# Head outputs scaled by their root and gated in one operation per head, in a hybrid attention layer

**Trace summary.** The page is one execution under the profiler, slowest core; times in us unless marked ns, Lnnn a source line. Parts: engine busy times, 40 slices in busy tenths (PEclk is TensorE's granted clock), DMA queues, the critical chain, the costliest instruction groups (busy, mean ns, idle before and its releaser), DMA issues.

```text
span 317.2 us, 5045 instructions; the slowest of 8 cores (310.7 to 317.2 us)
## 1 busy us (share of the span) xinstructions
PE 229.6 (72%) x1629; PEld 116.7 (37%) x1629; DVE 166.6 (53%) x295; ACT 134.5 (42%) x223; POOL 90.2 (28%) x115
## 2 busy tenths in 40 slices
PE   0033118639998999997987899989898688689820
PEld 0012114306445454543443445345444434354400
DVE  0015051364458233745689687485881616756563
ACT  1123020562555145544671353726646805952411
POOL 8400022000000102433367732813750311430312
PEclk9999999956999999998997999999998959959995
DMA  5999999999940094800290095767809903401403
GB/s 81 211 212 163 138 153 233 158 239 250 192 67 0 0 121 55 124 35 35 23 171 7 35 109 158 81 88 205 129 0 122 143 3 91 176 3 66 177 23 133
DMA packets 26526, 35.00 MB, mean 110 GB/s; under 512 B 4671, under 2 KB 20994, under 8 KB 26500
## 3 DMA queue, kind: packets, MB, share of 16 engines
q0 software_dynamic: 20832, 21.52, 47.2%
q1 hardware_dynamic: 5668, 13.15, 13.0%
HBM read 46.22 MB, written 5.77 MB: 164 GB/s over the span
## 4 chain that ended last, share of the span: by engine, by line
PE 44%; DMA 19%; DVE 14%; issue 8%; ACT 7%; POOL 6%; another core or an unknown queue 1%; DVEq 0%; ACTq 0%; POOLq 0%
PE psb L520 43%; DMA arena<-wlr 13%; DMA arena<-wout 6%; DVE arena L981 3%; PE psb L768 1%; DVE arena L1254 1%; POOL arena L1281 1%; DVE arena L1136 1%; POOL arena L1338 1%; DVE arena L1249 1%; POOL arena L1328 1%; ACT arena L808 1%; POOL arena L1315 1%; ACT arena L886 1%
## 5 line engine op out<-in xcount | busy, mean ns | idle before, releaser
L520 PE MATMUL psb<-arena 128*128 128x512 bf16 (+8 forms) x1373 | 212.3, 311 | 70.6 <-ACT arena L808 23.8
L520 PEld LDWEIGHTS psb<-arena 128*128 128x128 bf16 (+3 forms) x1373 | 101.0, 102 | 175.5 <-issue 108.0
L950 ACT ACTIVATE arena<-psb 128x1024 bf16<-128x1024 f32 x32 | 32.4, 1032 | 19.2 <-PE psb L520 19.1
L768 PE MATMUL psb<-arena 128*128 128x129 bf16 x256 | 21.9, 234 | 4.6 <-ACT arena L950 2.7
L1272 POOL DMA_DIRECT2D arena<-win x6 | 5.4, 914 | 67.3 <-PE psb L520 67.3
L1308 POOL TENSOR_TENSOR arena<-arena 128x512 bf16<-128x512 f32 (+1 forms) x12 | 13.7, 1157 | 26.4 <-DVE arena L1091 26.4
L981 DVE TENSOR_TENSOR arena<-arena 128x512 f32<-128x512 f32 x24 | 14.7, 685 | 11.7 <-ACT arena L817 11.7
L768 PEld LDWEIGHTS psb<-arena 128*128 128x128 bf16 x256 | 16.2, 103 | 12.2 <-issue 12.2
L1328 POOL TENSOR_TENSOR arena<-arena 128x512 f32<-128x512 f32 x12 | 16.1, 1348 | 14.2 <-DVE arena L1110 14.2
L824 ACT ACTIVATE arena<-arena 128x512 bf16<-128x512 f32 x15 | 10.9, 801 | 17.0 <-DVE arena L995 15.6
L975 DVE TENSOR_TENSOR arena<-arena 128x1024 bf16<-128x1024 f32 x3 | 3.7, 1218 | 25.7 <-DMA arena<-xT 25.7
(11 more groups left out here) (108 smaller groups left out, 229.1 us busy)
## 6 DMA issues: line engine op xcount, KB each, us to landing
arena<-win POOLq DMA_DIRECT2D x7, 1024.0 KB, 40.4
arena<-wmod POOLq DMA_DIRECT2D x6, 1024.0 KB, 20.8
arena<-xT POOLq DMA_DIRECT2D x4, 1024.0 KB, 39.6
arena<-xtm SPq DMA_DIRECT2D x6, 512.0 KB, 3.7
arena<-xT SPq DMA_DIRECT2D x2, 1024.0 KB, 15.4
arena<-wout POOLq DMA_DIRECT2D x2, 1024.0 KB, 15.7
yp<-arena SPq DMA_DIRECT2D x4, 512.0 KB, 2.7
ndk<-arena SPq DMA_DIRECT2D x4, 256.0 KB, 2.9
```

What stands on the lines that cost most here:

```text
L520: return nc.tensor.matmul(out, lhsT=lhsT, rhs=rhs, start=start, stop=stop)
L768: ins = nc.tensor.matmul(psb(it, qb)[:, m * 129:(m + 1) * 129], lhsT=es_[:, m, i * 256 + qb * 128:i * 256 + (qb + 1) * 128], rhs=vap, star ...
L950: a.activation(out=E[n % 4], in_=psb2(it), func=AF.Exp, scale=SCALE_ATT).then_inc(EV[it][0], 1)
```

**Old kernel.**

| what | value |
|---|---|
| median of 3 runs (lowest to highest) | 315.31 us (314.64 to 316.05) |
| profiled execution, its own time | 318.25 us |
| its span on the slowest core (all cores) | 317.2 us (310.7 to 317.2) |
| TensorE matmul busy | 229.6 us, 72% of the span |
| VectorE busy | 166.6 us, 53%, 295 instructions |
| ScalarE busy | 134.5 us, 42% |
| GpSimd busy | 90.2 us, 28% |
| chain that ended last | PE 44%, DMA 19%, DVE 14%, issue 8%, ACT 7%, POOL 6% |

**Reference program.**

```python
def rmsnorm(x, gain):
    x32 = x.astype(jnp.float32)
    y = x32 * lax.rsqrt(jnp.mean(x32 * x32, axis=-1, keepdims=True) + EPS)
    return (y * gain.astype(jnp.float32)).astype(x.dtype)

def merge_heads(o_gla, o_diff, gate, gla_gain, diff_gain, lam_init, w_out_l):
    bsz, n = gate.shape[0], gate.shape[1]
    og = rmsnorm(o_gla.astype(gate.dtype), gla_gain).reshape(bsz, n, GLA_WIDTH)
    od = (rmsnorm(o_diff, diff_gain) * (1.0 - lam_init)).reshape(bsz, n, DIFF_WIDTH)
    o = jnp.concatenate([og, od], axis=-1) * jax.nn.silu(gate)
    return jnp.einsum('blm,md->bld', o, w_out_l)
```

**Modification.** The two operations over all heads of a post are replaced by one `scalar_tensor_tensor` per head, `(output * root) * gate`, straight into `ogb`; the intermediate `on1` is gone. The wait for the transpose that last read `ogb` moves ahead of the post's first operation. One increment, at the last head's operation, now says both that the input has been read and that `ogb` is written; before, the first operation gave the one (`EV`) and the second the other (`ogb`).

```diff
-        on1 = [t.take([128, 4, 128], F32) for _ in range(2)]
...
-                    P.wait_ge(sem("ogb"), n + 1)
+                    P.wait_ge(*EV[("hp",) + it[1:]])
...
                     V.wait_ge(sem("rsh"), n + 1)
+                    if n >= 2:
+                        V.wait_ge(*MM[("ot",) + POSTS[n - 2]])
+
                     if T == "s":
                         V.wait_ge(sem("od"), NTH[("ap", 2, half)])
-                        ins = v.tensor_tensor(out=on1[i][:, 0:2, :], in0=od[2][:, :, half, :], in1=rsh[i][:, 0:2].unsqueeze(2).to_broadcast([128, 2, 128]), op=ALU.mult)
-                    elif half == 0:
...
-                        ins = v.tensor_tensor(out=ov, in0=pv, in1=rv.unsqueeze(3).to_broadcast([128, 2, 2, 128]), op=ALU.mult)
-                    else:
-                        V.wait_ge(sem("od"), NTH[("ap", T // 2, 3)])
-                        ins = v.tensor_tensor(out=on1[i], in0=od[T // 2][:, T % 2], in1=rsh[i].unsqueeze(2).to_broadcast([128, 4, 128]), op=ALU.mult)
-                    ins.then_inc(EV[it][0], 1)
-                    V.wait_ge(*EV[it])
-                    if n >= 2:
-                        V.wait_ge(*MM[("ot",) + POSTS[n - 2]])
-                    if T == "s":
                         V.wait_ge(sem("G"), 12)
-                        v.tensor_tensor(out=ogb[i][:, 0:256].rearrange("p (t v) -> p t v", t=2), in0=on1[i][:, 0:2, :],
-                                        in1=Gt[:, 4:6, 512 + half * 128:640 + half * 128], op=ALU.mult).then_inc(sem("ogb"), 1)
+                        heads = [(t_, od[2][:, t_, half, :], Gt[:, 4 + t_, 512 + half * 128:640 + half * 128]) for t_ in range(2)]
                     else:
                         V.wait_ge(sem("G"), NTH[("G", half, T)])
-                        v.tensor_tensor(out=ogb[i], in0=on1[i].rearrange("p h v -> p (h v)"), in1=Gt[:, T, half * 512:(half + 1) * 512],
-                                        op=ALU.mult).then_inc(sem("ogb"), 1)
+                        if half == 0:
+
+                            V.wait_ge(sem("hsq"), PNO[(T | 1, 0)] + 1)
+                            o_ = [psb(("go", T // 2), h % 2)[:, (T % 2 * 2 + h // 2) * 128:(T % 2 * 2 + h // 2 + 1) * 128] for h in range(4)]
+                        else:
+                            V.wait_ge(sem("od"), NTH[("ap", T // 2, 3)])
+                            o_ = [od[T // 2][:, T % 2, h, :] for h in range(4)]
+                        heads = [(h, o_[h], Gt[:, T, half * 512 + h * 128:half * 512 + (h + 1) * 128]) for h in range(4)]
+                    for h, oh, gh in heads:
+                        ins = v.scalar_tensor_tensor(out=ogb[i][:, h * 128:(h + 1) * 128], in0=oh, scalar=rsh[i][:, h:h + 1], in1=gh,
+                                                     op0=ALU.mult, op1=ALU.mult)
+                    ins.then_inc(EV[it][0], 1)
```

More of the change, by code:

```diff
@@ L1193, in dve @@
                     V.wait_ge(sem("rsh"), n + 1)
-                    if T == "s":
-                        V.wait_ge(sem("od"), NTH[("ap", 2, half)])
-                        ins = v.tensor_tensor(out=on1[i][:, 0:2, :], in0=od[2][:, :, half, :], in1=rsh[i][:, 0:2].unsqueeze(2).to_broadcast([128, 2, 128]), op=ALU.mult)
-                    elif half == 0:
[L1199 to L1202, removed]
-                        ins = v.tensor_tensor(out=ov, in0=pv, in1=rv.unsqueeze(3).to_broadcast([128, 2, 2, 128]), op=ALU.mult)
-                    else:
-                        V.wait_ge(sem("od"), NTH[("ap", T // 2, 3)])
-                        ins = v.tensor_tensor(out=on1[i], in0=od[T // 2][:, T % 2], in1=rsh[i].unsqueeze(2).to_broadcast([128, 4, 128]), op=ALU.mult)
-                    ins.then_inc(EV[it][0], 1)
-                    V.wait_ge(*EV[it])
                     if n >= 2:
@@ L1211, in dve @@
                     if T == "s":
+                        V.wait_ge(sem("od"), NTH[("ap", 2, half)])
                         V.wait_ge(sem("G"), 12)
-                        v.tensor_tensor(out=ogb[i][:, 0:256].rearrange("p (t v) -> p t v", t=2), in0=on1[i][:, 0:2, :],
-                                        in1=Gt[:, 4:6, 512 + half * 128:640 + half * 128], op=ALU.mult).then_inc(sem("ogb"), 1)
+                        heads = [(t_, od[2][:, t_, half, :], Gt[:, 4 + t_, 512 + half * 128:640 + half * 128]) for t_ in range(2)]
                     else:
                         V.wait_ge(sem("G"), NTH[("G", half, T)])
-                        v.tensor_tensor(out=ogb[i], in0=on1[i].rearrange("p h v -> p (h v)"), in1=Gt[:, T, half * 512:(half + 1) * 512],
-                                        op=ALU.mult).then_inc(sem("ogb"), 1)
+                        if half == 0:
[9 more added lines that the diff above has]
+                    ins.then_inc(EV[it][0], 1)
                 elif k == "ap":
```

**After the run.** The kernel now needs 0.98% less time.

The changed kernel takes 312.62 us as the median of 20 runs (310.46 to 330.43), against 315.98 (314.23 to 318.27) for the kernel before. The ratio is 0.9902, with a 95% interval of 0.9876 to 0.9927; some executions in which one die ran long, 330.43 among them, are left out of it. So the change saves 1.0%, about 3.1 us.

A forecast was written before the change was run, and what follows sets the result against it. From about 190 us no single engine is full; TensorE, ScalarE and VectorE hand over in a chain. Zero gain before 236 us and three posts saving 0.4 us each, 1.2 us in all, gave 314.1 us, range 312.7 to 315.6.

The forecast's parts named there:

- within 0.5%: Whole kernel: time stays within 0.5% of before, chance 0.65; faster by over 0.5% 0.28, slower by over 0.5% 0.07.
- The cost of an operation: VectorE, head posts: one new operation on 128 elements per partition with a per-partition scalar takes about 0.35 us.
- The three counted posts: Behind the output weights' load, posts near 276, at 279.8 and at 301.8 us each save 0.4, together 1.2 us.
- The zero ahead of the weights' load: Before 236 us: a bank released about 0.5 us later offsets 0.4 given back by earlier posts; net gain zero.
- The way to slower: Recurrent-head tile pairs keep banks longer, 1.5 us, and one VectorE operation is stretched by 0.6 beside GpSimd: 317.4 us.

**Why the forecast had the sign and the counted links right, and a gain too small.**

The kernel became 1.0% faster (ratio 0.9902, 0.9876 to 0.9927), 3.1 us. The forecast was 1.2 us, with "within 0.5%" as the likeliest case; the measured 312.62 us lies 0.1 us below its range of 312.7 to 315.6. The forecast started from 315.31, the median of three runs; the median of 20 is 315.98. In the mean of the eight cores the gain was 2.60 us, about twice what was counted.

**The main cause.** A post scales and gates the head outputs of one tile and half. Four short operations on 128 elements hold VectorE 1.11 to 1.14 us where two long ones, the second waiting for the first, took 1.56. The links that this shortens on the path, with a pair of GpSimd operations that loses less beside the short ones, are worth 2.1 to 2.2 us of the 2.60 by which the mean of the eight cores' spans fell. The rest is TensorE's clock, which falls less often because TensorE waits less for the posts: its mean over the executions rose from 0.9297 to 0.9332.

**The cost of an operation was right.** About 0.35 us was worked out from larger shapes, 0.31, and from the 57 ns that a per-partition scalar adds; 0.341 and 0.347 were measured. (The two add up to 0.37, so the hit is in part one of rounding.)

**The three counted posts were right.** Three times 0.4, 1.2 us, was counted behind the load of the output weights. The two of them between the second and third output projections give 0.36 and 0.42, read on a core at full clock before and after, and the last post 0.34, 1.1 in sum.

**The zero ahead of the weights' load was wrong, by 0.5 us.** The forecast set one gain of 0.4 against one later release of a PSUM bank. The later release came as forecast: the matmul waits 1.00 us in place of 0.57. But two posts pay in there. In the kernel before, the first held VectorE for 1.69 us up to the next gate, its gating operation stretched to 0.84, and the second for 1.53; this is its core 7:

```profile
225.00 0.68 DVE L1203 TENSOR_TENSOR arena<-psb,arena 128x512 f32<-128x512 f32 x1
...
225.93 0.84 DVE L1217 TENSOR_TENSOR arena<-arena 128x512 bf16<-128x512 f32 x1 [0.24 <-DVE arena L1203]
226.69 0.68 DVE L1110 SCALAR_TENSOR_TENSOR arena<-arena,psb 128x512 f32<-128x512 f32 x1
...
228.99 0.68 DVE L1203 TENSOR_TENSOR arena<-psb,arena 128x512 f32<-128x512 f32 x1
...
230.52 0.68 DVE L1110 SCALAR_TENSOR_TENSOR arena<-arena,psb 128x512 f32<-128x512 f32 x1
```

Core 7 of the changed kernel:

```profile
224.17 1.12 DVE L1211 SCALAR_TENSOR_TENSOR arena<-psb,arena 128x128 bf16<-128x128 f32 x4
...
225.21 0.68 DVE L1109 SCALAR_TENSOR_TENSOR arena<-arena,psb 128x512 f32<-128x512 f32 x1
...
227.51 1.11 DVE L1211 SCALAR_TENSOR_TENSOR arena<-psb,arena 128x128 bf16<-128x128 f32 x4
...
228.54 0.67 DVE L1109 SCALAR_TENSOR_TENSOR arena<-arena,psb 128x512 f32<-128x512 f32 x1
```

They now hold it 1.04 and 1.03. That gives VectorE 1.15 us; the later release leaves 0.5 of it for the load. With the six posts of half 0 changed alone, the load is issued 0.5 us earlier, as with all 14; with only the other eight changed, 0.05 earlier, no more than with all posts as before and TensorE's waits filled.

**A term was missing: GpSimd beside VectorE, 0.56 us.** The sum treated the root, computed on GpSimd, as fixed. It isn't. In the kernel before, GpSimd's two small operations for the last post of the prompt tiles (tile 3) took 0.46 and 1.52 us while VectorE ran the two long operations of the post ahead; after, 0.22 and 1.14. With that one post ahead put back in two operations they took 0.71 and 1.52. In the traces of both kernels and of all four experiments, every GpSimd power (the second of the two) that was slowed ended 0.89 to 0.91 us after the one VectorE operation, with both inputs in SBUF, that it had begun beside; so a shorter operation costs it less. Of the 0.62 us by which the pair got shorter, 0.38 comes from that, and 0.24 from the scalar step, the first of the two, which began 0.01 us ahead of VectorE's operation and wasn't held. The Trainium skill, "SBUF — State Buffer", says in the section "Who interferes with whom" that a VectorE instruction with two SBUF inputs contends with a GpSimd instruction that reads SBUF, and in its summary for kernel authors that the second to issue blocks until the first finishes. The rows agree, with 0.08 to 0.09 and 0.89 to 0.91 us from VectorE's end to GpSimd's. The forecast had seen this only as a risk, from the other side, as a VectorE operation stretched beside GpSimd.

**A second term was missing: the clock.** Between the second and third output projections TensorE does many small matmuls and waits for one post after another. In the profiled execution before, its granted clock fell from 1.00 to 0.50, from 2.4 to 1.2 GHz, on 7 of 8 cores there; with the shorter posts on 3 of 8. The cause was isolated: with the posts as before and those waits filled with matmuls whose result is overwritten, no core had a fall from the filled waits to the third projection, the way from the first to the third projection went from 26.21 us on average to 24.98, and the ratio was 0.9951 (0.9917 to 0.9986). The change itself brings 24.34 on average, and 23.66 at full clock: the links give 1.3 there and the clock 0.4 to 0.5. Over the executions the mean clock follows the posts of half 1, three of which lie in this stretch: 0.9332 with them changed alone, as with the whole change, and 0.9297 with those of half 0 changed alone, as before. The Trainium skill, "TensorE: Matmul & The Clock Gate", Part 1, has TensorE's clock set by how busy the engine has been, with 1.2 and 2.4 GHz as the two states; the two levels in the rows and the filled waits agree.

**The way to slower didn't come.** It put 1.5 us on banks held longer and 0.6 on a stretched VectorE operation. One matmul waits 0.43 us longer for its bank, and two posts ahead of the weights' load more than pay for it.

**What stays open.** 0.5 + 1.3 + 0.34 us at full clock and 0.4 to 0.5 of clock make 2.6 to 2.7, against 2.60 ± 0.44 measured in the mean of the cores. The slowest core gained 3.1, which its interval of ± 0.25% doesn't separate from that. How the clock's part spreads over executions is known from one trace of each kernel and from mean clocks (0.9297 before, 0.9332 after, 0.9395 with the waits filled). The one trace after has a high clock, 0.9375, and with the eight posts of half 1 changed alone 6 of 8 cores had a half-clock stretch between the second and third projections, where the whole change has 3; so that share varies. With the one post of tile 2 put back in two operations, the slowest core showed no loss beyond the noise (ratio 0.9913 against 0.9902) and the mean clock fell only to 0.9322, though its trace has stretches on all eight cores. The changed posts and the filled waits were not run together.

**What to carry to other kernels.**

Two dependent operations over a whole tile can cost more than several fused ones over parts of it, though those are more instructions: each element is passed once and not twice, the wait between the two goes, and a GpSimd operation that begins beside a short one is held for less (1.14 us in place of 1.52). When a link is shortened, look in the same stretch at who ran beside it (here GpSimd) and at who waited behind it (here TensorE, whose clock fell in the wait). Two effects that meet in one stretch must be counted each as often as it occurs, not set against each other one to one.

**What the runs showed of the hardware that was not expected.**

- TensorE's granted clock fell to half although no single wait of those filled later was longer than 1.32 us; some 2.5 us of throwaway matmuls inside three such waits kept it at 1.00 and made the kernel 0.5% faster.
- A GpSimd operation on 128x4 elements that took 1.04 us in most places took 1.52 beside one VectorE operation with two SBUF inputs, and another 0.46 or 0.71 in place of 0.23. Beside a VectorE operation of the same size with one input in PSUM it took 1.04. Wherever it was slowed, it ended 0.89 to 0.91 us after the end of the one operation with two SBUF inputs that it had begun beside, 144 times in six traces.
- How much a half-clock stretch costs depends on where it ends. In the kernel before, one of 6.8 us cost about 1.3 us behind the second projection on five cores and 2.0 on a sixth, where it began 1.2 us or more later; one of 3.4 us that was over before the third projection's matmuls cost nothing. After the change one of 6.8 us cost 2.2 to 2.3 (25.85 and 25.96 against 23.66), since the third projection starts earlier and lies deeper in it.
